# A hybrid encoder step: norms, rotation and transposes of latents and queries move into the input projection, and two delta tiles are loaded during attention

## The chip, the cores and the metric
The kernel runs on one core of one Trainium2 chip. The metric is the device time of one execution in microseconds (us); before the change its median is 2021.6 us over 3 runs (2019.99 to 2028.02). Engines are called by the profile's short names: PE (TensorE), PEld (its weight loads), DVE (VectorE), ACT (ScalarE), POOL (GpSimd), SP (SyncE, which only issues transfers here; SPq is its queue).

## The reference
One layer over 1024 prompt positions and 32 sample positions, with two parallel branches behind one input projection. The parts that the change touches are the second branch's norms and rotation, and where its and the first branch's inputs come from:

```
mod = c @ w_ada + b_ada                       # shift, scale, gate
h = rms(x, norm_gain) * (1 + scale) + shift
qkv, z_a, beta, alpha, q, ckv, kr, z_b, g_a, g_b = split(h @ w_in)
# branch a: short convolution, gated delta rule over 64-row chunks, state S
o_a, conv_new, s_new = deltanet(qkv, beta, alpha, conv_buf, s0)
# branch b: latent attention, 8 heads
q_nope = rms(q[..., :128], q_nope_norm);  q_rope = rope(rms(q[..., 128:], q_rope_norm), pos)
ckv_new = rms(ckv, kv_norm);              kr_new = rope(rms(kr, k_rope_norm), pos)
k_nope = rms((ckv_all @ w_uk) per head, k_nope_norm);  v = ckv_all @ w_uv
s = (q_nope . k_nope + q_rope . kr_all) * 192**-0.5, masked by blocks of 64;  o_b = softmax(s) @ v
u_a = o_a * silu(z_a);  u_b = o_b * silu(z_b)
y = x + gate * ((sigmoid(g_a) * (u_a @ w_o_dn) + sigmoid(g_b) * (u_b @ w_o_mla)) @ w_out)
```

All is 32-bit. The large products are made of three matmuls each: an operand is split into a high and a low part (HH and HL, WH and WL, UH and UL, LH and LL), and low x high, high x low and high x high are summed.

## The kernel before
Work is cut into tiles of 128 tokens: eight of the prompt and one of the 32 sample tokens, called tile 8; attention also has two tiles of cached latents. Stages follow each other, and at the end of each all engines meet (`meet`). Within a stage each engine works its own list in the order written, and semaphores order the engines among each other.

*Projection* (84 to 1046 us of the span, function `pe_pass01`, L1909). 73 chunks of 128 output columns. A chunk is 24 triples of matmuls (8 blocks of the inner dimension, 3 products, 3 parts of the tokens; L1964), and its result lies in three banks of the accumulator (PSUM); two chunks alternate in banks 0 to 5. ACT copies a finished chunk out (L1789 and others), for the 24 qkv chunks DVE convolves it (L2071, L2074), and SP stores it to memory. SP loads weights for two chunks at a time; ACT makes their high part (L1769), DVE their low part (L2061). `ORDER` is the order of the chunks.

Between the matmuls stand *side jobs* of the delta branch: transposes and small products in banks 6 and 7 (`pe_side`, L1976). Per tile: `kt` and `qt` (transposes of keys and queries, L1999), `kk` and `qk` (products of a tile, L2002), `vt` (values, L2006); per prompt tile `f1` to `f3` (L2010), which join the two halves of an inverse. The inverse of the 64-row blocks is eliminated column by column on DVE (L2123, L2126; Wraw and hf in the trace), and then that of the sample block (from L2130). All side jobs share banks 6 and 7, so one waits until the result of the one before has been read (`s_sr`, side_product_read). The table `side` gives each its place: number 2p stands after the fourth of chunk p's eight inner blocks, 2p+1 behind the chunk. The three engines that read the results have them in their lists at the same chunk.

*Latents* (1046 to 1253 us, `pe_latents`, L464). Per tile PE transposes the latent (tile latT) and the rotary key to token-major form (L416, L417); ACT squares, DVE computes the norm and the rotation (`dve_latent`, L546 to L565; tiles lat and kr); PE transposes back (L421, L422); ACT and DVE split into LH and LL (L508, `dve_lat_lo`). PE then multiplies the latent with the value and key weights (L433, 48 matmuls; the weights are split on the way into UH and UL, L520 and L606), keys are normalised (L582, tile kn), transposed (L440) and copied to kT (L514).

*Attention* (1253 to 1573 us). 9 query tiles of 8 heads: scores (L714 to L716), maximum (DVE, L873), exponential (ACT, L784), transposes of the probabilities (L727), product with the values (L739). In bank 7, small transposes (L700, four at a time): of the raw queries of the next tile (`qraw`, three jobs), of its normalised parts (`qsq`, two), of its rotated parts (`qrs`, two), and of the output (`on`, two). ACT copies and squares the raw queries (L770, L771), DVE computes the norms (`dve_q_norms`), POOL rotates (`pool_attention`, L813 to L823).

*Delta* (1573 to 1705 us). Over nine tiles in sequence the state is applied and updated (L1293); each tile loads six blocks of 512 KB (DQ, `load` in `sp_delta`, L1235) and a gate (ZA). Four tiles fit; the first loads are issued when the stage begins. *Branches* and *output* follow, to 2021.5.

Of the kernel before, what the change touches and what calls it, by code (L numbers as in the profile page):

```python
# [21 lines left out]
P = 128  # L22
D = 1024
# [11 lines left out]
NT = SEQ // P  # L35
TOK = SEQ + DEC
# [23 lines left out]
ORDER = list(range(8, 16)) + list(range(0, 8)) + [C_MISC] + list(range(16, C_MISC))  # L60
UNITS = [ORDER[n:n + 2] for n in range(0, 16, 2)] + [[C_MISC]] + [ORDER[n:n + 2] for n in range(17, NCHUNK, 2)]
# [37 lines left out]
def build(nc, a, o, scr, ctx):  # L99
# [76 lines left out]
    Pm = euf[HB:P, 512:1024].rearrange("p (h n) -> p h n", h=H)  # L176
    p1.close()
# [27 lines left out]
    s_av = sem("decay_vectors_loaded")  # L205
# [27 lines left out]
    s_edT = sem("edges_transposed")  # L233
    s_edc = sem("edge_rows_ready")
# [27 lines left out]
    NKT = NT + PAST // P + 1  # L262
# [3 lines left out]
    rotk = sb(p2, "rotk", [P, NT + 1, 2, ROPE])  # L266
# [4 lines left out]
    rotq = sb(p2, "rotq", [P, NT + 1, 2, ROPE])  # L271
# [5 lines left out]
    lat = sb(p2a, "lat", [P, KV])  # L277
    kr2 = sb(p2a, "kr2", [P, 2, ROPE])

    kvg = sb(p2a, "kvg", [P, KV])  # L280
    latT = sb(p2a, "latT", [P, KR + 1, P])
    gq = sb(p2a, "gq", [P, 2, ROPE])
    lst = sb(p2a, "lst", [P, 3, H + 2])
    lrt = sb(p2a, "lrt", [P, 2, ROPE])
    kn = sb(p2a, "kn", [P, H * HD])
    rot = kn[:, 0:(NT + 1) * ROPE].rearrange("p (t n) -> p t n", n=ROPE)
    Uraw = sb(p2a, "Uraw", [P, 2, KR, 256])
    ksq = Uraw[:, 0].rearrange("p a b -> p (a b)")
# [19 lines left out]
    ari = sb(p2b, "ari", [P, 4])
    p2b.close()
# [3 lines left out]
    s_tab = sem("mla_vectors_loaded")  # L313
    s_rot = sem("rotary_tables_ready")
# [5 lines left out]
    s_la = sem("latent_token_major")  # L320
# [18 lines left out]
    s_qe = sem("q_ready")  # L339
# [19 lines left out]
    def sp_latents(sp):  # L359
        sp_lraw(sp, 0, 0)  # L360
        for i in range(2, 8):
            if i == 2:
                sp.wait_ge(s_la, 1)
                sp_lraw(sp, 1, 1)
                sp_lout(sp, 0, P, o["new_ckv_prompt"][0, 0, 0:P], o["new_krope_prompt"][0, 0, 0:P])
            if i == 4:
                sp.wait_ge(s_la, 2)
                sp_lraw(sp, 2, 2)
                sp_lout(sp, 1, P, o["new_ckv_prompt"][0, 0, P:2 * P], o["new_krope_prompt"][0, 0, P:2 * P])
            sp.wait_ge(s_ul, i - 1)  # L370
            sp_w_u(sp, i)
        with sp.Fori(2, NT) as t:
            sp.wait_ge(s_la, t + 1)
            sp_lraw(sp, t + 1, t + 1)
            sp_lout(sp, t, P, o["new_ckv_prompt"][0, 0, bass.ds(t * P, P)], o["new_krope_prompt"][0, 0, bass.ds(t * P, P)])
        for i in range(PAST // P):

            sp.wait_ge(s_lb, NT + i)
            sp.wait_ge(s_lout, 32 * NT)
            sp.dma_start(lat[:, :], a["cache_ckv"][0, 0, i * P:(i + 1) * P]).then_inc(s_lca, 16)  # L380
            for d in range(2):
                sp.dma_start(kr2[:, d], a["cache_krope"][0, 0, i * P:(i + 1) * P]).then_inc(s_lca, 16)
# [9 lines left out]

    def sp_latents_early(sp):

        sp.dma_start(rot[:, :, :], a["rotary_tables"].rearrange("(t p) n -> p t n", p=P)).then_inc(s_tab, 16)
        sp.dma_start(kvg[:, :], a["kv_norm"].to_broadcast([P, KV])).then_inc(s_tab, 16)
        sp.dma_start(gq[:, 0], a["q_rope_norm"].to_broadcast([P, ROPE])).then_inc(s_tab, 16)
        sp.dma_start(gq[:, 1], a["k_rope_norm"].to_broadcast([P, ROPE])).then_inc(s_tab, 16)
        for i in range(2):
            sp_w_u(sp, i)  # L400

    def sp_lraw(sp, t, tile):
        sp.dma_start(latT[:, 0:KR], scr["proj"][C_CKV:C_CKV + KR, :, bass.ds(tile * P, P)].rearrange("c p n -> p c n")).then_inc(s_lraw, 16)
        sp.dma_start(latT[0:MISC, KR], scr["proj"][C_MISC, 0:MISC, bass.ds(tile * P, P)]).then_inc(s_lraw, 16)

    def sp_lout(sp, t, n, ckv, kr):
        sp.wait_ge(s_lat, t + 1)
        sp.dma_start(ckv, lat[0:n, :]).then_inc(s_lout, 16)
        sp.dma_start(kr, kr2[0:n, 0]).then_inc(s_lout, 16)


    def pe_lat_tokens(pe, t):

        pe.wait_ge(s_lraw, 32 * (t + 1))
        for c in range(KR):
            pe.transpose(PS[:, 0, c * P:(c + 1) * P], latT[:, c], ident)  # L416
        pe.transpose(PS[:, 1, 0:MISC], latT[0:MISC, KR], ident[0:MISC, 0:MISC]).then_inc(s_la, 1)  # L417

    def pe_lat_back(pe):
        for c in range(KR):  # L420
            pe.transpose(PS[:, 2, c * P:(c + 1) * P], lat[:, c * P:(c + 1) * P], ident)  # L421
        pe.transpose(PS[:, 3, 0:P], kr2[:, :, :].rearrange("p a b -> p (a b)"), ident).then_inc(s_lb, 1)  # L422

    def pe_up(pe, slot, j, bank, done, first=False, read=None):

        for half in range(2):
            if first:
                pe.wait_ge(s_ul, 4 * (1 - j) + 2 * half + 2)
            if read is not None:
                pe.wait_ge(s_kT, 2 * read - 1 + half)  # L430
            for r in range(KR):
                for l, u, begin in ((LL, UH, True), (LH, UL, False), (LH, UH, False)):
                    last = pe.matmul(PS[:, bank + half], l[:, slot, r], u[:, j, r, 512 * half:512 * half + 512],  # L433
                                     start=(r == 0 and begin), stop=(r == KR - 1 and l is LH and u is UH))
        last.then_inc(done, 1)

    def pe_keys_back(pe, t):
        pe.wait_ge(s_kn, t + 1)
        for h in range(H):
# [3 lines left out]
    def later(t):  # L443

        return not isinstance(t, int) or t > 0

    def latent_steps(eng, step):  # L450
        step(0, 0)
        with eng.Fori(0, (NT - 4) // 2) as i:
            step(2 * i + 1, 1)
            step(2 * i + 2, 0)
        for t in range(NT - 3, NKT):
# [1808 lines left out]
```

## Time and profile before
| | us |
|---|---|
| median of 3 runs | 2021.6 (2019.99 to 2028.02) |
| profiled execution | 2023.3 |
| its span | 2021.5 |
| mean granted clock of PE | 0.949 |
| PE busy | 1825.8 (90%) |
| DVE busy | 919.0 (45%) |
| ACT busy | 623.9 (31%) |
| POOL busy | 241.8 (12%) |

The span is the time from the first to the last recorded instruction; times below are counted from its start. PE's granted clock is the share of its full speed of 2.4 GHz; at 0.5 it runs at 1.2 GHz. Busy shares are averages over stages that differ much, so each stage is read by itself. In a timeline a row is a run of equal instructions: start, busy time, engine, line, operation, result and operands, number of them; in brackets how long the engine was idle before, and which instruction released it. Matmuls overlap, so that the start of the next row, and not the busy time, says how long one takes from PE's time.

### The profile page before, as it was taken

To read this page: it belongs to the slowest core of one execution; us is meant where nothing else is said; L and a number is where in the kernel's file an instruction comes from. 1 tells how busy PE (TensorE), PEld (TensorE's weight loads), DVE (VectorE), ACT (ScalarE), POOL (GpSimd) and SP (SyncE) were. 2 spreads that over 40 slices of the span, in tenths; PEclk is the share of its full clock that TensorE was granted. 3 is DMA by queue.
4 is the path that set the end of the run, shared out by engine and by line. 5 is a ranking of instruction groups with operands and counts; after the bars stand their busy time and mean duration, and the time that the engine had idled before them with its cause. 6 is when DMAs were issued, how large, how long until landed. Compare 5 with 4: busy or idle time off the path is not lost. (4 is left out here: it accounts for less than half of the span.)

```text
span 2021.5 us, 28732 instructions
## 1 busy us (share of the span) xinstructions
PE 1825.8 (90%) x11162; PEld 1671.7 (83%) x11162; DVE 919.0 (45%) x1850; ACT 623.9 (31%) x1177; POOL 241.8 (12%) x193
## 2 busy tenths in 40 slices
PE   6899999999999999999976986589999776999898
PEld 2699999999999899999975774467877675999887
DVE  0554444645442798300005643456564346342333
ACT  2322224544432421222103332344433234120110
POOL 0111111334443000000000000333111000000000
PEclk9899999999999999999987998699999787999899
DMA  9222223577886733444223101122110994533321
GB/s 324 82 89 101 95 85 100 167 198 229 223 224 176 222 114 130 124 136 122 89 88 104 42 26 34 46 63 74 38 48 27 343 340 147 182 116 104 103 85 68
DMA packets 225310, 258.01 MB, mean 128 GB/s; under 512 B 41745, under 2 KB 192318, under 8 KB 225052
## 3 DMA queue, kind: packets, MB, share of 16 engines
q1 hardware_dynamic: 223756, 251.80, 39.8%
q10 hardware_dynamic: 1264, 4.39, 0.6%
q8 instruction: 86, 1.41, 0.3%
q14 instruction: 44, 0.36, 0.1%
q0 software_dynamic: 160, 0.05, 0.0%
HBM read 164.33 MB, written 91.88 MB: 127 GB/s over the span
## 5 line engine op out<-in xcount | busy, mean ns | idle before, releaser
L1964 PE MATMUL PS<-HH,WL 128*128 128x352 f32 (+1 forms) x1752 | 387.3, 329 | 4.9 <-DVE mod L2089 4.9
L1964 PE MATMUL PS<-HH,WH 128*128 128x352 f32 (+1 forms) x1752 | 379.3, 324 | 0.0
L1964 PE MATMUL PS<-HL,WH 128*128 128x352 f32 (+1 forms) x1752 | 378.8, 324 | 0.0
L1964 PEld LDWEIGHTS PS<-HH,WL 128*128 128x128 f32 (+1 forms) x1752 | 296.6, 190 | 7.2 <-issue 5.0
L1964 PEld LDWEIGHTS PS<-HH,WH 128*128 128x128 f32 (+1 forms) x1752 | 301.5, 188 | 0.3
L1964 PEld LDWEIGHTS PS<-HL,WH 128*128 128x128 f32 (+1 forms) x1752 | 298.8, 188 | 0.2
L2061 DVE TENSOR_TENSOR WL<-Wraw,WH 128x2048 fp32r<-128x2048 f32 (+1 forms) x37 | 92.9, 2512 | 190.7 <-ACT WH L1769 190.3
L1789 ACT ACTIVATE R<-PS 128x1056 f32<-128x1056 f32 (+1 forms) x49 | 51.5, 1051 | 265.7 <-PE PS L1964 265.6
L813 POOL TENSOR_TENSOR qrr<-qtok,qst 128x512 f32<-128x512 f32 x9 | 10.4, 1157 | 812.5 <-DVEq L840 812.5
L2074 DVE SCALAR_TENSOR_TENSOR R<-R,colA 128x1059 f32<-128x1059 f32 x72 | 97.2, 1349 | 5.8 <-issue 0.4
L739 PE MATMUL PS<-V,pT 128*128 128x128 f32 (+1 forms) x624 | 87.1, 283 | 12.9 <-ACT pT L800 12.7
L739 PEld LDWEIGHTS PS<-V,pT 128*128 128x128 f32 (+1 forms) x624 | 78.1, 194 | 19.3 <-ACT pT L800 17.2
L784 ACT ACTIVATE pr<-PS,amx 128x128 f32<-128x128 f32 (+8 forms) x72 | 51.4, 714 | 135.9 <-DVE amx L873 135.8
L1127 PE MATMUL PS<-FH,VL 128*128 128x352 f32 x384 | 84.1, 327 | 4.2 <-DVE FL L1106 4.2
L433 PE MATMUL PS<-UH,LL 128*128 128x512 f32 x176 | 72.9, 414 | 16.4 <-DVE UL L606 11.3
L714 PE MATMUL PS<-kT,qT 128*128 128x512 f32 (+4 forms) x208 | 85.3, 493 | 1.0 <-DVEq L854 1.0
L1127 PE MATMUL PS<-FL,VH 128*128 128x352 f32 x384 | 83.5, 326 | 0.0
L1127 PE MATMUL PS<-FH,VH 128*128 128x352 f32 x384 | 83.4, 325 | 0.0
L2071 DVE TENSOR_SCALAR R<-R,colA 128x1059 f32<-128x1059 f32 x24 | 19.9, 830 | 138.8 <-ACT R L1783 138.8
L433 PE MATMUL PS<-UL,LH 128*128 128x512 f32 x176 | 71.0, 403 | 0.0
L433 PE MATMUL PS<-UH,LH 128*128 128x512 f32 x176 | 70.5, 401 | 0.0
L1127 PEld LDWEIGHTS PS<-FH,VL 128*128 128x128 f32 x384 | 66.1, 191 | 5.0 <-issue 5.0
(303 smaller groups left out, 2922.1 us busy)
## 6 DMA issues: line engine op xcount, KB each, us to landing
scratch_proj<-R SPq DMA_DIRECT2D x72, 576.0 KB, 3.3
Wraw<-in_w_in SPq DMA_DIRECT2D x36, 1024.0 KB, 6.8
Wraw<-in_w_ada SPq DMA_DIRECT2D x12, 1024.0 KB, 6.6
job<-scratch_proj SPq DMA_DIRECT2D x18, 512.0 KB, 6.5
fr<-scratch_u SPq DMA_DIRECT2D x16, 528.0 KB, 5.1
gr<-scratch_proj SPq DMA_DIRECT2D x16, 528.0 KB, 3.6
qraw<-scratch_proj SPq DMA_DIRECT2D x9, 768.0 KB, 5.6
R<-scratch_gcum SPq DMA_DIRECT2D x9, 512.0 KB, 5.2
```

Source lines behind the costliest of these rows:

```text
L433: last = pe.matmul(PS[:, bank + half], l[:, slot, r], u[:, j, r, 512 * half:512 * half + 512], start=(r == 0 and begin), stop=(r == KR - 1 ...
L714: pe.matmul(out, qT[:, i % 2, h], kT[:, h, c:c + w], start=True, stop=False)
L739: last = pe.matmul(PS[:, 6, (h % 4) * P:(h % 4 + 1) * P], pT[0:w, x % 2, k], V[0:w, base // P + k, h * HD:(h + 1) * HD], start=(k == 0), s ...
L784: act.activation(pr[:, x % 2, 0:n], scores_of(x), ACT.Exp, bias=amx[:, x % 2, 1:2], scale=SCALE, accum_out=ars[:, x // 4 % 2, x % 4:x % 4 ...
L813: pool.tensor_tensor(qrr[:, :, :], qtok[:, :, HD:QH], r, ALU.mult)
L1127: last = pe.matmul(PS[:, 3 * (n % 2) + b, 0:TB], w[:, l % 2, k, (n % 2) * P:(n % 2) * P + P], u[:, k, b * TB:(b + 1) * TB], start=(k == 0 ...
L1789: act.activation(stage[0:m, p % 2, 0:TOK].rearrange("p (b n) -> p b n", b=3), PS[0:m, b0:b0 + 3, 0:TB], f).then_inc(s_stage, 1)
L1964: last = pe.matmul(PS[0:m, 3 * (p % 2) + b, 0:TB], w[:, u % 2, k, j * P:j * P + m], x[:, k, b * TB:(b + 1) * TB], start=(k == 0 and first) ...
L2061: dve.tensor_tensor(WL[:, u % 2, :, 0:n], Wraw[:, u % 2, :, 0:n], WH[:, u % 2, :, 0:n].bitcast(F32), ALU.subtract).then_inc(s_wlo, 1)
L2071: dve.tensor_scalar(cv, x[:, 0:XW - 3], taps[0], None, ALU.mult)
L2074: last = dve.scalar_tensor_tensor(cv, x[:, i:i + XW - 3], taps[i], cv, ALU.mult, ALU.add)
```

## The change
The norms, rotations and transposes of latents and queries become side jobs of the projection, and their results go through scratch memory. New jobs: `lt` (five transposes to token-major; ACT squares, and DVE's `latent` computes norm and rotation from the accumulator and only then marks the banks as read), `lb` (five transposes back, ACT copies, SP stores to scratch latT and krT), `qa` and `qb` (8 and 4 transposes of raw queries), `qc` and `qd` (8 each of the normalised and rotated parts; stored to scratch qT and qrT), and `ed` (two transposes that stood behind the last chunk before). POOL rotates the queries in the projection (`rope`). The side table has four places per chunk in place of two; the jobs of before keep the odd places of the new count (after the fourth inner block and behind the chunk), `lt`, `lb`, `qa` to `qd` and `ed` take the even ones (after the second and the sixth).

The order of the chunks puts beta, alpha and the rotary key (C_MISC) at place 8 and latents and queries behind the values. Jobs of keys and queries start at chunk 20 (23 before), the elimination at chunk 40 with 19 chunks to spread over (43 and 11 before), and `f1` of tile 0 stands in chunk 60 (behind the middle of chunk 56 before).

The stage of latents only loads latT and krT, splits them and multiplies; the keys have two pairs of banks. Attention loads finished queries. In its second but last tile SP issues the loads of the delta stage's tiles 0 and 1 (`load_delta`), into memory that attention leaves free (DQhigh).

```diff
-ORDER = list(range(8, 16)) + list(range(0, 8)) + [C_MISC] + list(range(16, C_MISC))
+ORDER = list(range(8, 16)) + [C_MISC] + list(range(0, 8)) + list(range(16, 24)) + list(range(C_CKV, C_ZB)) \
+    + list(range(C_Q, C_CKV)) + list(range(C_ZA, C_Q)) + list(range(C_ZB, C_MISC))
...
-    S0 = 46
+    S0 = 40
+    def at(half_chunk):
+        return 2 * half_chunk + 1
...
-    W_INV, N_INV = 43, 11
-    F0 = 112
+    W_INV, N_INV = S0 // 2 + 20, 19
+    F0 = 120
+    L0, L_STEP, Q0, Q_STEP = 4 * 31, 6, 4 * 48, 10
+    for t in range(NKT):
+        if t <= NT:
+            side[L0 + L_STEP * t] = ("lt", t)
+        side[L0 + L_STEP * t + 4] = ("lb", t)
+    for t in range(NT + 1):
+        for i, kind in zip((0, 2, 6, 8), ("qa", "qb", "qc", "qd")):
+            side[Q0 + Q_STEP * t + i] = (kind, t)
+    side[4 * 29] = ("ed", 0)
...
-                if k == 3 and 2 * p in side:
-                    pe_side(pe, side[2 * p])
-            last.then_inc(s_chunk, 1)
-            if 2 * p + 1 in side:
-                pe_side(pe, side[2 * p + 1])
+                if k == KD - 1:
+                    last.then_inc(s_chunk, 1)
+                if k % 2 and 4 * p + k // 2 in side:
+                    pe_side(pe, side[4 * p + k // 2])
...
+        if kind == "lt":
+            pe.wait_ge(s_lraw, 32 * (t + 1))
+            for c in range(KR):
+                pe.transpose(PS[:, 6, c * P:(c + 1) * P], lraw[:, c], ident)
+            x = pe.transpose(PS[:, 7, 0:ROPE], lraw[0:ROPE, KR], ident[0:ROPE, 0:ROPE])
...
+    def latent(dve, t):
+        half = ROPE // 2
+        r = lst[:, 1]
+        dve.wait_ge(s_tab, 96)
+        dve.wait_ge(s_lsq, t + 1)
+        dve.tensor_scalar(lst[:, 0, 0:1], lst[:, 0, 0:1], 1.0 / KV, EPS, ALU.mult, ALU.add)
+        dve.tensor_scalar(lst[:, 0, 1:2], lst[:, 0, 1:2], 1.0 / ROPE, EPS, ALU.mult, ALU.add)
+        dve.drain()
+        rsqrt(dve, r, lst[:, 2], lst[:, 0])
+        if t:
+            dve.wait_ge(s_lout, 32 * t)
+        dve.scalar_tensor_tensor(lat, PS[:, 6], r[:, 0:1], kvg, ALU.mult, ALU.mult)
+        dve.scalar_tensor_tensor(lrt[:, 0], PS[:, 7, 0:ROPE], r[:, 1:2], gq[:, 1], ALU.mult, ALU.mult)
+        dve.drain()
+        cos, sin = rot[:, t, 0:half], rot[:, t, half:ROPE]
+        for lo in (0, half):
+            dve.tensor_tensor(lrt[:, 1, lo:lo + half], lrt[:, 0, lo:lo + half], cos, ALU.mult)
+            dve.tensor_tensor(lrt[:, 2, lo:lo + half], lrt[:, 0, half - lo:ROPE - lo], sin, ALU.mult)
+        dve.drain()
+        for d in range(2):
+            dve.tensor_tensor(kr2[:, d, 0:half], lrt[:, 1, 0:half], lrt[:, 2, 0:half], ALU.subtract)
+            dve.tensor_tensor(kr2[:, d, half:ROPE], lrt[:, 1, half:ROPE], lrt[:, 2, half:ROPE], ALU.add)
+        dve.drain().then_inc(s_lat, 1)
+        dve.sem_inc(s_sr, 1)
...
     def load_q(sp, i):
-        sp.dma_start(qraw[:, :], scr["proj"][C_Q:C_Q + 12, :, i * P:(i + 1) * P].rearrange("c p n -> p c n")).then_inc(s_qraw, 16)
+        if i >= 2:
+            sp.wait_ge(s_sc, H * (i - 1) if i > 2 else 1)
+        sp.dma_start(q_of(i), scr["qT"][i].rearrange("p (h n) -> p h n", h=H)).then_inc(s_ql[i % 2], 16)
+        sp.dma_start(qr_of(i).bitcast(F32), scr["qrT"][i].rearrange("p (h n) -> p h n", h=H)).then_inc(s_ql[i % 2], 16)
...
+            if i == NQ - 2:
+                for t in range(2):
+                    load_delta(sp, t)
...
-        load(0)
-        load(1)
         load_gate(0)
+        load_gate(1)
         for t in range(2, NSL):
-            load(t)
+            load_delta(sp, t)
```

PE's list in the projection, in the chunk where the first latent's transposes now stand. L1964 and, after the change, L1892 are the projection's matmuls; L2002 and L1926 are `qk` of a tile. Before, from one side job to the next:

```order
L2002 MATMUL PS<-R,job 128x128 [waits side_product_read]
L2002 MATMUL PS<-R,job 128x128 x7
L1964 MATMUL PS<-HH,WL 128x352 x3
L1964 MATMUL PS<-HL,WH 128x352 x3
L1964 MATMUL PS<-HH,WH 128x352 x3
L1964 MATMUL PS<-HH,WL 128x352 x3
L1964 MATMUL PS<-HL,WH 128x352 x3
L1964 MATMUL PS<-HH,WH 128x352 x3
L1964 MATMUL PS<-HH,WL 128x352 x3
```

After, L1938 and L1939 are the job `lt` of tile 0:

```order
L1938 MATMUL PS<-cst,R 128x128 [waits latent_raw_loaded,side_product_read]
L1938 MATMUL PS<-cst,R 128x128 x3
L1939 MATMUL PS<-cst,R 128x64
L1892 MATMUL PS<-HH,WL 128x352 x3
L1892 MATMUL PS<-HL,WH 128x352 x3
L1892 MATMUL PS<-HH,WH 128x352 x3
L1892 MATMUL PS<-HH,WL 128x352 x3
L1892 MATMUL PS<-HL,WH 128x352 x3
L1892 MATMUL PS<-HH,WH 128x352 x3
L1926 MATMUL PS<-R,job 128x128 [waits side_product_read]
L1926 MATMUL PS<-R,job 128x128 x7
```

Between a latent's transposes and the next job, which waits until they have been read, stand six triples; before, at least twelve stand between two jobs.

PE's list where attention begins (L433 and L440 are the last keys of the stage of latents, L700 the small transposes, L714 the first scores). Before:

```order
L440 MATMUL PS<-cst,kn 128x128 x7
L700 MATMUL PS<-cst,qraw 128x128 [waits q_raw_loaded,engines_through_a_pass]
L700 MATMUL PS<-cst,qraw 128x128 x3
L700 MATMUL PS<-cst,qraw 128x128 [waits q_raw_loaded,small_transposes_read]
L700 MATMUL PS<-cst,qraw 128x128 x3
L700 MATMUL PS<-cst,qraw 128x128 [waits q_raw_loaded,small_transposes_read]
L700 MATMUL PS<-cst,qraw 128x128 x3
L700 MATMUL PS<-cst,qsq 128x128 [waits q_normalised,small_transposes_read]
```

After (L413 the keys, L579 to L581 the scores):

```order
L413 MATMUL PS<-cst,kn 128x128 x7
L579 MATMUL PS<-kT,q 128x128 [waits q_loaded_0,engines_through_a_pass]
L580 MATMUL PS<-krL,q 128x128
L581 MATMUL PS<-krH,q 128x128
L579 MATMUL PS<-kT,q 128x128
```

The seven jobs of tile 0 and two of tile 1 that stood ahead of the first scores are gone; the first scores wait for a load.

## Rows read from the trace of the kernel before

**Rows 1.** Windows by stage: us, busy PE, PEld, DVE, ACT, POOL, clock, DMA, GB/s

```profile
84.00:1046.00 962.00, 941.00 (x6093) 928.83 (x6094) 433.32 (x605) 301.70 (x451) 166.73 (x117) 0.99 0.46 141
1046.00:1253.00 207.00, 155.97 (x721) 125.75 (x720) 105.38 (x377) 61.62 (x113) 0.00 (x0) 0.90 0.19 59
1281.00:1573.00 292.00, 260.29 (x1640) 212.06 (x1639) 165.28 (x439) 124.38 (x279) 61.94 (x56) 0.96 0.18 50
1573.00:1705.00 132.00, 101.21 (x792) 96.52 (x792) 63.37 (x235) 49.68 (x234) 0.00 (x0) 0.82 0.84 290
```

**Rows 2.** Timeline of ACT, last chunks (start, busy, engine, operation, idle before)

```profile
1046.51 1.05 ACT L1789 ACTIVATE R<-PS 128x1056 f32<-128x1056 f32 x1 [10.60 <-PE PS L1964]
```

**Rows 3.** Timeline of PE, start of attention

```profile
1253.13 1.12 PE L700 MATMUL PS<-cst,qraw 128*128 128x128 f32 x4 [1.39 <-ACTq L355]
...
1280.74 0.63 PE L714 MATMUL PS<-kT,qT 128*128 128x128 f32 x2
```

**Rows 4.** Timeline of PE, a stalled side job and the next one

```profile
665.28 1.97 PE L2006 MATMUL PS<-cst,job 128*128 128x128 f32 x8 [3.81 <-ACT job L1869]
...
674.32 1.04 PE L2006 MATMUL PS<-cst,job 128*128 128x128 f32 x8
...
675.11 0.73 PE L1964 MATMUL PS<-HH,WL 128*128 128x352 f32 x3
```

**Rows 5.** Windows behind that stalled job

```profile
666.00:670.00 4.00, 4.00 (x17) 4.00 (x16) 2.78 (x5) 3.20 (x9) 0.00 (x0) 0.50 0.90 266
672.00:676.00 4.00, 4.00 (x29) 3.99 (x28) 3.48 (x8) 1.31 (x2) 0.00 (x0) 1.00 0.44 125
```

**Rows 6.** Timeline of PE and DVE, first latent's norm

```profile
1067.07 0.22 DVE L565 TENSOR_TENSOR kr<-lrt 128x64 f32<-128x64 f32 x1
...
1067.34 1.12 PE L421 MATMUL PS<-cst,lat 128*128 128x128 f32 x4 [5.89 <-DVE kr L565]
```

**Rows 7.** Timeline of DVE and PE, end of the inverse

```profile
798.01 0.09 DVE L2130 MEMSET hf<- 8x32 f32 x1 [0.19 <-issue]
...
828.39 0.61 PE L2010 MATMUL PS<-cst,R 64*64 64x64 f32 x8 [1.18 <-DMA R<-scratch_nl]
```

**Rows 8.** Waits of PE, 84 to 1046 (us in total, times, longest)

```profile
PE PS L1999 <- DMA R<-scratch_proj: 6.5, 6, 1.7
...
PE PS L2002 <- DVE dcy L2152: 4.2, 1, 4.2
```

**Rows 9.** Timeline of DVE, three taps of a convolution

```profile
392.80 6.11 DVE L2074 SCALAR_TENSOR_TENSOR R<-R,colA 128x1059 f32<-128x1059 f32 x3
```

**Rows 10.** Page, groups of instructions: busy, mean ns

```profile
L2074 DVE SCALAR_TENSOR_TENSOR R<-R,colA 128x1059 f32<-128x1059 f32 x72 | 97.2, 1349 | 5.8 <-issue 0.4
```

**Rows 11.** Timeline of PE, latents

```profile
1073.12 0.77 PE L433 MATMUL PS<-UH,LL 128*128 128x512 f32 x1 [3.46 <-DVE UL L606]
...
1105.34 0.60 PE L421 MATMUL PS<-cst,lat 128*128 128x128 f32 x4
...
1133.69 0.60 PE L421 MATMUL PS<-cst,lat 128*128 128x128 f32 x4
```

**Rows 12.** Timeline of PE and DVE, heads and ends of attention tiles

```profile
1310.72 0.60 PE L714 MATMUL PS<-kT,qT 128*128 128x256 f32 x2
...
1312.13 0.60 PE L714 MATMUL PS<-kT,qT 128*128 128x256 f32 x2
...
1468.33 1.02 PE L714 MATMUL PS<-kT,qT 128*128 128x512 f32 x2
...
1472.97 1.02 PE L714 MATMUL PS<-kT,qT 128*128 128x512 f32 x2
...
1548.86 0.69 DVE L889 TENSOR_TENSOR on<-PS,ari 128x512 f32<-128x512 f32 x1
...
1567.19 0.69 DVE L889 TENSOR_TENSOR on<-PS,ari 128x512 f32<-128x512 f32 x1
```

**Rows 13.** Timeline of PE, start of the delta stage

```profile
1582.51 5.46 PE L1293 MATMUL PS<-S,DQ 128*128 128x128 f32 x24 [13.40 <-DMA DQ<-scratch_at]
```

More of the change, by code:

```diff
@@ L406, in sp_lout @@
[L406 to L422, printed above, removed]
@@ L424, in pe_up, with sp_latents @@
-    def pe_up(pe, slot, j, bank, done, first=False, read=None):
+        for t in range(2):
+            sp_latent(sp, t)
+    def sp_latents(sp):
+        for i in range(2, 8):
+            sp.wait_ge(s_ul, i - 1)
+            sp_w_u(sp, i)
+        sp.dma_start(krT[:, :], scr["krT"]).then_inc(s_krl, 16)
+        for t in range(2, NKT):
+            sp_latent(sp, t)
+        sp.wait_ge(s_ll, 3)
+        load_q(sp, 0)
+    def pe_up(pe, t, j, bank, done):
         for half in range(2):
-            if first:
+            if t == 0:
@@ L428, in pe_up @@
                 pe.wait_ge(s_ul, 4 * (1 - j) + 2 * half + 2)
-            if read is not None:
-                pe.wait_ge(s_kT, 2 * read - 1 + half)
             for r in range(KR):
                 for l, u, begin in ((LL, UH, True), (LH, UL, False), (LH, UH, False)):
-                    last = pe.matmul(PS[:, bank + half], l[:, slot, r], u[:, j, r, 512 * half:512 * half + 512],
+                    last = pe.matmul(PS[:, bank + half], l[:, t % 2, r], u[:, j, r, 512 * half:512 * half + 512],
@@ L441, in pe_keys_back @@
         last.then_inc(s_kt, 1)
[L443 to L455, printed above, removed]
-            step(t, t % 2)
-    def made(t):
-        if not isinstance(t, int) or t + 2 < NT:
-            return t + 2
-        return NT if t == NT else None
-    def pe_latents(pe):
-        pe_lat_tokens(pe, 0)
-        pe.wait_ge(s_lat, 1)
-        pe_lat_back(pe)
-        pe_lat_tokens(pe, 1)
-        def step(t, slot):
+    def pe_latents(pe):
+        for t in range(NKT):
@@ L471, in step @@
             pe.wait_ge(s_ll, t + 1)
-            if later(t):
+            if t:
                 pe.wait_ge(s_vv, t)
-            pe_up(pe, slot, 1, 6, s_vp, first=not later(t))
-            if not isinstance(t, int) or t + 1 < NKT:
-                if isinstance(t, int) and NT <= t + 1 < NKT - 1:
-                    pe.wait_ge(s_lca, 48 * (t + 2 - NT))
-                else:
-                    pe.wait_ge(s_lat, t + 2 if not isinstance(t, int) or t + 1 < NT else NT + 1)
-                pe_lat_back(pe)
@@ L743, in pe_attention @@
     def pe_attention(pe):
-        for job in jobs[-1, LATE]:
-            pe_job(pe, job)
         pe_scores(pe, 0)
@@ L787, in act_attention @@
     def act_attention(act):
-        for job in jobs[-1, LATE]:
-            act_job(act, job)
         act_exp(act, 0)
@@ L793, in act_attention @@
                 act_exp(act, x + 1)
-            for job in jobs.get((x, EARLY), []):
-                act_job(act, job)
             nk = min(4, len(keys_of(x // H)[2]))
@@ L875, in dve_attention @@
     def dve_attention(dve):
-        for job in jobs[-1, LATE]:
-            dve_job(dve, job)
         dve_max(dve, 0)
@@ L2101, in dve_pass01 @@
                 dve_decay(dve, dve_steps[w])
-            if 2 * w in side:
-                dve_side(dve, side[2 * w])
+            for i in range(2):
+                if 4 * w + i in side:
+                    dve_side(dve, side[4 * w + i])
             if w - 1 in periods:
```

654 lines of the change are left out of this document (332 added, 322 removed).

## The prediction

> **What bounds the kernel now.** I read the busy time by stage first, then each stage's own timeline. In the first stage, 84 to 1046 us, TensorE is busy for 941 of 962 us at a granted clock of 0.99 [rows 1]: whatever is put into this stage costs TensorE time. Late in it, where no side job stands between the matmuls, ScalarE picks up finished chunks 11.65 us apart, 10.60 idle and 1.05 busy [rows 2]; 73 such chunks would be 850 us, so side jobs and the waits they bring are about 110 of the 962. In the other three stages TensorE is idle for 51 of 207, 32 of 292 and 31 of 132 us [rows 1], and between the stages of latents and of attention lie 28 us in which it does little but wait: the first query transposes start at 1253.13 and the first scores at 1280.74 [rows 3]. So the change carries work out of stages that wait for a chain of small steps into one that is full. Whether it pays is decided by how much of the chains comes along as waiting of TensorE in front of the next side job.
>
> **The change, first what it adds to the projection.** *Transposes.* Latents bring 9 x 5 and 11 x 5 of them, queries 9 x (8 + 4 + 8 + 8), together 352. Eight cost TensorE 0.79 us start to start (674.32 to 675.11 [rows 4]); with the start of the matmul behind them I take 0.107 each, so +38.
>
> *The latents' normalisation.* All side jobs share two banks of the accumulator, and each waits until the one before has been read. A latent's transposes are released only when VectorE has finished its whole norm and rotation. In the profile TensorE idles 5.89 us from the end of the transposes to that of this chain [rows 6]. The new form does the rotation in eight small steps in place of two fused and two plain ones; some 1 us more, an estimate from the 0.22 us that the last such step takes [rows 6]. That makes about 6.9 us. The next side job stands six triples of matmuls further on, and a triple starts every 0.485 us (a chunk's 24 in 11.65 [rows 2]), so 2.91 us are covered. For all nine latents a job of keys, queries or values is that next one, so at least 4.0 us of waiting each. VectorE and ScalarE work their lists in order and also serve the chunk (splits, evacuation) there: I add 1.4 us for that, 5.4 in all. Behind the stuck side job stands the projection itself, since TensorE takes its matmuls in order. On top comes the clock: after 3.81 us of idleness the next eight transposes took 1.97 us busy in place of 1.04 [rows 4]; the granted clock from 666 to 670 was 0.50, that is 1.2 GHz, and 1.00 again from 672 on [rows 5]. Some 4 us at half speed are 2 us besides the wait. I take these 2, and 0.6 for the first value tile, which already waits for a store and now also follows a latent. 9 x 8 = +72. Bounds: 9 x 4 = 36 if the queues are empty and the clock holds; 9 x 12 = 108 if each chain also queues behind one split and one reduction.
> The Trainium skill ("TensorE: Matmul & The Clock Gate", section "HAM oscillation — how this bites in real kernels") says that an idle stretch that comes back at every step of a loop lets the clock fall anew at each step. One row here agrees, with 3.81 us of idleness; by the rule all nine waits pay, which is the 2 us that I took, and without it the term would be 54.
>
> *The inverse.* Elimination of the 64-column blocks is squeezed into chunks 40 to 59, and the first job that uses its result moves from chunk 56 to 60. The last block's elimination, the store and the load take 30.4 us (798.01 to the waiting job at 828.39 [rows 7], idle 1.18 us there). Before, the distance in the program was two and a half chunks; now it is one and a half, some 19 us with the jobs between, and the chain starts behind a split of the weights, some 5 us into its chunk. 5.4 + 30.4 - 19.2 = 17 us of waiting, 2.5 for the clock: +19.5 (between 5, if chunks there are longer, and 30).
>
> *Convolution under the key and query jobs.* These start three chunks earlier and now meet convolved chunks in three periods instead of one. Today's only wait of that sort is 4.2 us [rows 8], some 6 with its slow clock; two smaller ones could come and this one go, so I take nothing (bounds -6 and +10). The cover is the chunk's 11.65 us of matmuls over VectorE's taps, 6.11 us for three at their slowest [rows 9]; without it each period would cost its own wait. The queries' jobs are released by copies on ScalarE or VectorE of about the size of an evacuation (1.05 us [rows 2]) or of two, under the 2.91 us to the next job: nothing, or 9 us if one per tile queues behind an evacuation. Of the six waits for key loads, 6.5 us together [rows 8], most fall in stretches that now wait for something else: -4. SyncE's queue gets the loads and stores of latents and queries, and its waits for a latent's norm stand ahead of chunk stores and weight loads; weights come for two chunks at a time, 23 us ahead, which hides a wait of 7: nothing, or up to 10 where two such waits follow each other. Sum of this stage: 38 + 72 + 19.5 - 4 = +125, bounds +85 and +170.
>
> **What it takes out.** *Latents.* The first up-projection starts at 1073.12 behind 27 us of loads, transposes and norms [rows 2, 11]; values of the second tile end at 1105.34. After, weights and ready latents are loaded at once; what stays is the pipeline of weight loads and splits: -20 (between -10 and -27). A step lasts 14.2 us (two of them from 1105.34 to 1133.69 [rows 11]), of which 48 matmuls and the keys' transposes are about 11.8; two further transposes and the waits for key norms go, as the keys' banks are doubled: ten steps at 2.4, -24. With 1 at the end, -45. *The lead into attention*: 1253.13 to 1280.74 [rows 3] becomes one load already in place: -27. Together -72.
>
> *Attention.* Undisturbed heads show what a tile needs: 1.41 us in tile 1 (two key blocks, 1310.72 to 1312.13) and 4.64 in tile 6 (seven, 1468.33 to 1472.97) [rows 12]. A line through these, not under 1.4, gives 24.8 us for one head of each of eight tiles, 199 for eight heads. The ninth tile, with no queries left to prepare, has 18.3 us from 1548.86 to 1567.19 [rows 12]. With two small output jobs a tile and 6 us at both ends that is 230 of today's 292: -62. Some waits in the short tiles will stay, so I take -57. From below: only the transposes, 224 x 0.107 = -24. The two delta tiles' 6.3 MB are issued ahead of tile 7's gates, in heads that last 8 x 5.3 us by the same line, with few other transfers: nothing, or 10 if the last gates and stores queue behind them.
>
> *Delta.* TensorE's first 13.40 us, a wait for loads [rows 13], go. It is busy for 101 of the stage's 132 us, and the DMA engines for 84% of it at 290 GB/s [rows 1]; at that rate the 6.3 MB are 22 us of transfers that no longer stand ahead of the gates and the later tiles, so the later waits shrink too. I take -28 (TensorE alone would allow -31; -10 if the third tile then comes late in the first one's place).
>
> **Sum.** 125 - 72 - 57 - 28 = -32. The profiled execution lasts 2023.3 us, its span 2021.5, so about 1991; the median of the runs shown lies 1.7 lower, so 1990 is the forecast.
>
> **The rivals.** *Side jobs cost little* (chance 0.18). TensorE has other matmuls for 2.9 us, and jobs on even places may leave room. If each latent costs 4 us, the inverse 5, the stage grows by 38 + 36 + 5 - 4 = 75, and 75 - 157 = -82 gives 1940; against it speak the shared banks and the 5.89 us [rows 6].
> *No change* (0.15). Attention stays bound by small steps: if only 35 of 57 us come, and 15 of 28 in the delta stage, -122 against +125: 2025. For it speaks that the short tiles wait for ScalarE, against it the clean heads.
> *Slower, by VectorE's queue in chunks 20 to 60* (0.16). Where GpSimd works, VectorE's three taps took 6.11 us, 2.04 each, against a mean of 1.349 [rows 9, 10]. The rotation of nine query tiles moves onto GpSimd in this stage, and convolutions meet more key periods. If thereby each latent chain is late by 5 us more and the inverse by 10, the stage grows by 125 + 55 = 180: 2045. It decides from where the stage grows by more than the 157 that the rest gives back; measurably slower from about 167.
> The Trainium skill ("SBUF — State Buffer", section "Who interferes with whom") has it that a VectorE instruction with two inputs in SBUF and a GpSimd one that reads SBUF hold off each other wholly. Rows 9 and 10 agree in direction, with 0.7 us a tap; by that rule elimination steps under a rotation stand still, which is this rival.
>
> **Chances.** The forecast's own case, 1965 to 2011, has 0.51. Below 2011, with 0.5% (10 us) being what a measurement of this kernel can tell from no change: 0.51 + 0.18 less a little, 0.68; within: 0.16; slower: 0.16. The range goes from 1948, which cuts the best part of the first rival, to 2032, which cuts the slower one: 1948 to 2032.
>
> **What would show it.** In the changed profile: TensorE idle 4 to 7 us before the job right behind each latent's transposes, released by VectorE, and clock below 0.9 there; a wait of about 17 us before the first use of the inverse; the projection stage near 1085 us long; latent steps of 11.8 us; scores within 2 us of the stage's begin; tile 1 of attention 13 us; delta's first matmul at once, its stage near 104 us. The forecast is wrong if the projection stage is under 1050 or over 1115 us long, or attention over 250.

## The result and the profile after
The changed kernel takes 2049.31 us (2048.48 to 2049.99, 4 runs) against 2024.81 (2019.99 to 2029.88, 4 runs) for the kernel before: ratio 1.0121, 95% interval 1.0091 to 1.015. It is slower by 1.2%, where 1990 us were forecast; the time lies outside the range. The profiled execution's span is 2047.2 us, 25.7 more than before.

The two traces divide that by landmarks: the last chunk's evacuation, the first scores, the last transposes of attention, the end.

| stretch | before | after | difference | forecast |
|---|---|---|---|---|
| start to last evacuation | 1046.5 | 1212.3 | +165.8 | +125 |
| to first scores | 234.2 | 163.6 | -70.7 | -72 |
| to attention's last transposes | 287.3 | 234.5 | -52.8 | -57 |
| delta, branches, output | 453.5 | 436.8 | -16.7 | -28 |

The windows of the changed kernel by stage, as in [rows 1] (us; busy PE, PEld, DVE, ACT, POOL; granted clock; DMA share; GB/s):

```profile
84.00:1212.00 1128.00, 1007.83 (x6448) 987.67 (x6448) 559.58 (x965) 351.92 (x552) 252.80 (x207) 0.95 0.47 143
1212.00:1375.50 163.50, 138.12 (x618) 113.20 (x616) 67.06 (x174) 49.77 (x54) 0.00 (x0) 0.92 0.18 58
1376.00:1611.00 235.00, 227.03 (x1424) 185.57 (x1424) 111.35 (x293) 90.28 (x217) 0.00 (x0) 0.98 0.32 103
1611.00:1732.00 121.00, 100.82 (x792) 96.07 (x792) 64.55 (x236) 49.69 (x234) 0.00 (x0) 0.85 0.79 266
```

Outside the projection most of what was expected came: in attention PE is busy for 227 of 235 us, and the first scores stand 1.24 us behind the last job of the latents' stage, where [rows 3] had 28 us. Delta's first matmul waits 4.43 us for VectorE, where [rows 13] had 13.40 us for loads. Both on PE's timeline (start, busy, engine, line, operation, in brackets the idle time before and what ended it):

```profile
1372.63 1.97 PE L413 MATMUL PS<-cst,kn 128*128 128x128 f32 x8 [5.71 <-DVE kn L488]
1375.84 0.80 PE L579 MATMUL PS<-kT,q 128*128 128x128 f32 x2 [1.24 <-ACTq L368]
```

```profile
1615.42 5.46 PE L1081 MATMUL PS<-S,DQhigh 128*128 128x128 f32 x24 [4.43 <-DVE S L1161]
```

In the projection PE's idle time rose from 21 to 120 us and the clock fell from 0.99 to 0.95. PE's waits there (line that waits, engine and line that releases: us in total, times, longest):

```profile
PE PS L1963 <- DVE modr L2130: 24.7, 1, 24.7
PE PS L1923 <- DVEq L2167: 20.0, 2, 14.6
PE PS L1926 <- DVEq L2167: 17.7, 4, 7.3
PE PS L1930 <- DVEq L2167: 14.7, 3, 5.8
PE PS L1959 <- POOL R L1607: 14.6, 3, 5.1
PE PS L1923 <- DMA R<-scratch_proj: 8.3, 3, 3.7
PE PS L1892 <- DVE mod L2042: 4.9, 1, 4.9
```

L2167 is the end of a latent's norm. The jobs that wait for it are transposes of keys and queries (L1923), products of a tile (L1926) and transposes of values (L1930). L1963 is `f1`, L1959 `qd`, L2130 VectorE's copy of a `qd`, L1607 the end of a rotation. All nine jobs behind a latent waited, 20.0 + 17.7 + 14.7 = 52.4 us. Two of them, one wait for a rotation, and the wait ahead of `f1`, on PE's timeline:

```profile
543.76 3.78 PE L1926 MATMUL PS<-job 128*128 128x128 f32 x16 [7.27 <-DVEq L2167]
```

```profile
619.99 1.97 PE L1923 MATMUL PS<-cst,R 128*128 128x128 f32 x8 [14.62 <-DVEq L2167]
```

```profile
854.07 1.94 PE L1959 MATMUL PS<-cst,R 128*128 128x128 f32 x8 [5.11 <-POOL R L1607]
```

```profile
1026.78 1.06 PE L1963 MATMUL PS<-cst,R 64*64 64x64 f32 x8 [24.65 <-DVE modr L2130]
```

The clock does what [rows 5] showed: in the wait of 14.62 us it stands at 0.50, that is 1.2 GHz, and behind it it is still 0.50 for four us of full work.

```profile
612.00:619.90 7.90, 0.00 (x0) 0.00 (x0) 7.13 (x17) 0.00 (x0) 4.73 (x3) 0.50 0.50 199
620.00:624.00 4.00, 4.00 (x16) 4.00 (x17) 0.96 (x1) 1.01 (x1) 0.00 (x0) 0.50 0.48 148
624.00:628.00 4.00, 4.00 (x25) 4.00 (x24) 0.26 (x1) 0.00 (x0) 0.00 (x0) 0.93 0.00 0
```

I then counted PE's time in the projection from the two timelines row by row: idle time, and the time from one row's start to the next less the next one's idle time, for the matmuls of chunks and for side jobs apart.

| PE in the projection, us | before | after | difference | forecast |
|---|---|---|---|---|
| new side jobs | 0 | 39.0 | +39.0 | +38 |
| idle behind latents | 0 | 52.4 | +52.4 | +54 |
| idle ahead of `f1` | 1.2 | 24.7 | +23.5 | +17 |
| idle for rotations | 0 | 14.6 | +14.6 | 0 |
| other idle | 19.4 | 26.7 | +7.3 | -4 |
| old side jobs | 75.5 | 84.0 | +8.5 | |
| matmuls of chunks | 855.5 | 875.5 | +20.0 | |
| the last two (slow clock, restarts) | | | +28.5 | +20.5 |

The old side jobs and the matmuls of chunks are the same instructions before and after, so what they lost is put down to the clock and to the start of a triple behind one more job.

Three more rows of the changed kernel bear on `f1`, which needs two things: the blocks of the inverse, loaded from memory, and banks 6 and 7, which a copy of a `qd` must have read. They are the first step of the sample block's elimination, the issue of the last load that `f1` needs (it landed 3.3 us later, at 1025.5), and the copy:

```profile
991.63 0.09 DVE L2086 MEMSET hf<- 8x32 f32 x1 [0.19 <-issue]
1022.22 0.63 SPq L1377 DMA_DIRECT2D R<-scratch_nl  x1
1025.49 1.23 DVE L2130 COPY modr<-PS 128x1024 f32<-128x1024 f32 x1 [0.19 <-issue]
```

PE came to `f1` at 1002.1 (1026.78 less 24.65). Load and copy both stand behind the elimination, and the copy ended last, 1.2 us behind the load.

### The profile page after: what moved, and what is told of

Same layout as the page of the kernel before. It is cut to its first block and busy times, and to the rows that moved or that the text cites. A ratio compares the mean times of both kernels' runs of the same rounds, so it can differ in the third digit from the quotient of the medians.

```text
span 2047.2 us, 28652 instructions
## 1 busy us (share of the span) xinstructions
PE 1830.2 (89%) x11162; PEld 1682.2 (82%) x11162; DVE 946.3 (46%) x1845; ACT 621.6 (30%) x1146; POOL 256.8 (13%) x220
## 5 line engine op out<-in xcount | busy, mean ns | idle before, releaser
L1892 PE MATMUL PS<-HH,WL 128*128 128x352 f32 (+1 forms) x1752 | 398.9, 337 | 4.9 <-DVE mod L2042 4.9
L1892 PE MATMUL PS<-HL,WH 128*128 128x352 f32 (+1 forms) x1752 | 382.5, 327 | 0.0
L1892 PE MATMUL PS<-HH,WH 128*128 128x352 f32 (+1 forms) x1752 | 381.6, 326 | 0.0
L1892 PEld LDWEIGHTS PS<-HH,WL 128*128 128x128 f32 (+1 forms) x1752 | 299.7, 194 | 7.9 <-issue 5.1
L1892 PEld LDWEIGHTS PS<-HH,WH 128*128 128x128 f32 (+1 forms) x1752 | 303.7, 190 | 0.3
L1892 PEld LDWEIGHTS PS<-HL,WH 128*128 128x128 f32 (+1 forms) x1752 | 303.0, 191 | 0.2
L2014 DVE TENSOR_TENSOR WL<-Wraw,WH 128x2048 fp32r<-128x2048 f32 (+1 forms) x37 | 88.4, 2390 | 98.6 <-ACT WH L1673 97.3
L579 PE MATMUL PS<-kT,qT 128*128 128x512 f32 (+3 forms) x192 | 79.9, 498 | 0.0
L2024 DVE TENSOR_SCALAR R<-R,colA 128x1059 f32<-128x1059 f32 x24 | 21.1, 880 | 120.4 <-ACT R L1687 119.8
L1673 ACT ACTIVATE WH<-Wraw 128x2048 fp32r<-128x2048 f32 (+1 forms) x37 | 69.8, 1889 | 2.8 <-issue 2.7
```

What stands on the lines that cost most here:

```text
L579: pe.matmul(out, q_of(i)[:, h], kT[:, h, c:c + w], start=True, stop=False)
L1673: act.activation(WH[:, u % 2, :, 0:n], Wraw[:, u % 2, :, 0:n], ACT.Copy).then_inc(s_whi, 1)
L1892: last = pe.matmul(PS[0:m, 3 * (p % 2) + b, 0:TB], w[:, u % 2, k, j * P:j * P + m], x[:, k, b * TB:(b + 1) * TB], start=(k == 0 and first) ...
L2014: dve.tensor_tensor(WL[:, u % 2, :, 0:n], Wraw[:, u % 2, :, 0:n], WH[:, u % 2, :, 0:n].bitcast(F32), ALU.subtract).then_inc(s_wlo, 1)
```

## The experiments
All kernels are timed against the kernel before on the same chip; differences between experiments are read from these ratios, at 2027 us for the kernel before. The changed kernel's ratio of 1.0121 is 2051.5 there. Two theories: W, that each new wait is paid in full and returns its time when it is taken away; Q, that VectorE's or ScalarE's list is the bound and the next job waits instead.

| kernel | median, us | ratio to before | 95% interval |
|---|---|---|---|
| changed | 2049.31 | 1.0121 | 1.0091 to 1.015 |
| latents released early | 2011.12 | 0.9919 | 0.9899 to 0.9938 |
| sample block spread | 2027.29 | 0.9998 | 0.9988 to 1.0008 |
| `qd` later | 2047.27 | 1.0104 | 1.0084 to 1.0124 |
| these three | 1990.66 | 0.9811 | 0.9795 to 0.9827 |
| and `qd` copied by ScalarE | 1979.45 | 0.9762 | 0.9745 to 0.9779 |
| no rotation | 2031.89 | one run | |
| no preloading | 2070.21 | 1.0219 | 1.0192 to 1.0246 |
| four edits, gates first | 1965.64 | 0.9697 | 0.9681 to 0.9714 |

**Latents released early.**
```diff
 if kind == "lt":
+    if t:
+        act.wait_ge(s_lat, t)
     act.drain()
-    act.activation(ljunk, PS[:, 6], ACT.Square, accum_out=lst[:, 0, 0:1])
+    act.activation(ljunk, PS[:, 6], ACT.Copy)
+    act.activation(lrt[:, 0], PS[:, 7, 0:ROPE], ACT.Copy)
+    act.activation(PS[:, 6], PS[:, 6], ACT.Square, accum_out=lst[:, 0, 0:1])
...
+    act.drain().then_inc(s_sr, 1)
...
-dve.scalar_tensor_tensor(lat, PS[:, 6], r[:, 0:1], kvg, ALU.mult, ALU.mult)
+dve.scalar_tensor_tensor(lat, ljunk, r[:, 0:1], kvg, ALU.mult, ALU.mult)
...
-        dve.sem_inc(s_sr, 1)
```


> The latent's transposes are copied out of the accumulator by ScalarE (with the squares taken in place), and the banks count as read after that; norm and rotation on VectorE then work from the copy. Theory W (each new wait of TensorE in the projection is paid in full, with slow clock behind it): the nine waits, 52.4 us in the changed kernel, fall below 10, and the time falls by 50 to 65 us to about 1990. Rival Q (VectorE's and ScalarE's lists are the bound, so the next job waits instead): less than 20 us are saved.

It saves 2.0%, some 41 us: less than W's 50, twice Q's 20. The nine waits are gone from PE's waits. The first two lines are the waits for `f1` and for rotations, as before; the other three have grown:

```profile
PE PS L1968 <- DVE modr L2135: 24.3, 1, 24.3
PE PS L1964 <- POOL R L1607: 14.9, 3, 5.4
PE PS L1928 <- DMA R<-scratch_proj: 11.1, 4, 3.9
PE PS L1928 <- DVE dcy L2113: 10.4, 2, 8.0
PE PS L1928 <- ACT R L1792: 7.3, 1, 7.3
```

L1928 are transposes of keys and queries; 8.0 of the 10.4 us are one job, whose reduction on VectorE now stands behind a latent's norm. So W holds for about four fifths (41 of the 52.4 us), and Q for the rest.

**The sample block's elimination spread.**
```diff
...
             for j in inverse_columns(w):
                 eliminate(dve, Xt, Xtmp, HB, j)
+            if W_INV < w <= W_INV + 15:
+                for j in (2 * (w - W_INV) - 1, 2 * (w - W_INV)):
+                    eliminate(dve, Xs, Xtmp, DEC, j)
...
-        for j in range(1, DEC - 1):
-            eliminate(dve, Xs, Xtmp, DEC, j)
```


> The sample block's elimination, 26 us in one piece in chunk 59, is spread over chunks 41 to 55, two columns each. W: the 24.65 us wait ahead of the first f1 falls below 3 and the time by 22 to 28 us to about 2024. Q: the 26 us only move, norms of latents and queries come later and TensorE waits for them; less than 10 us are saved.

As W expected: 1.2%, some 25 us, and level with the kernel before. PE's wait ahead of `f1` is 1.8 us, for its load:

```profile
PE PS L1963 <- DMA R<-scratch_nl: 1.8, 1, 1.8
```

So the 24.7 us hung on the sample block, which stood ahead of both things that `f1` needs. Behind it came the load, which alone would have made PE wait 23.4 us, and the copy of `qd` (L2130), which added the last 1.2.

**`qd` three chunks behind the queries' last raw job.**
```diff
-        for i, kind in zip((0, 2, 6, 8), ("qa", "qb", "qc", "qd")):
+        for i, kind in zip((0, 2, 6, 14), ("qa", "qb", "qc", "qd")):
...
+            if kind == "qa" and t:
+                act.wait_ge(s_qrr, t)
...
+            if i:
+                pool.wait_ge(s_sd, turns["qd", i - 1] + 1)
             pool.tensor_copy(qrs[:, :, 0], x)
```


> The job qd stands 12 places behind the raw queries' last job in place of 6, so GpSimd has three chunks for the rotation. W: its three waits, 14.6 us, go with some 6 us of slow clock: 15 to 21 us less, about 2031. Q: the slow rotation holds the next query tile's jobs instead: under 7 us less.

No change that these runs can tell (1.0104 against 1.0121, the intervals overlap). The time is Q's, the mechanism is not: no job waits for a rotation any more, but the 14.6 us come back as 12.5, because the next job waits for VectorE's copy of `qd`, which at its new place stands behind eliminations and norms. And `f1` still waits, with no copy of a `qd` ahead of it now, for its load alone:

```profile
PE PS L1967 <- DMA R<-scratch_nl: 23.9, 1, 23.9
...
PE PS L1959 <- DVE modr L2134: 12.5, 3, 8.0
```

**The three together, then `qd` copied by ScalarE.**


> All three edits. W: the savings add up, 90 to 110 us, time 1940 to 1960, below the kernel before by 3 to 4%, projection stage near 1030 us. Q: VectorE's list is the bound once the waits are gone: above 2000.

3.1%, some 63 us against 69 for the three alone: they add up less a tenth. The time falls below the kernel before and below Q's 2000, but to 1991 and not to W's 1960. The largest wait left is 20.5 us for VectorE's copy of `qd` (the profiled execution is the longest of five, 2000.7 us; the others took 1989 to 1991):

```profile
PE PS L1964 <- DVE modr L2140: 20.5, 4, 12.5
```

```diff
-        if kind == "qd":
...
-            dve.tensor_copy(qrTs.rearrange("p (b n) -> p b n", n=512), PS[:, 6:8]).then_inc(s_sr, 1)
...
+        if kind == "qd":
...
+            act.activation(qrTs.rearrange("p (b n) -> p b n", n=512), PS[:, 6:8], ACT.Copy).then_inc(s_sr, 1)
```


> The three edits together, and the copy of qd out of the accumulator done by ScalarE, which has no elimination in its list. Theory W': a wait returned its time only where the engine that releases it was not itself held by another list; in the run with three edits 22 us wait for VectorE's copy of qd behind eliminations. With the copy on ScalarE these fall below 4 and the time by 20 to 28 us against that run, to about 1966. Rival Q: the slow rotation on GpSimd holds the queries at the next place; under 10 us less.

It saves 0.5%, some 10 us, half of what was expected and at Q's bound; the two traced executions lie 18 us apart, since the one with three edits was a long one. Q's mechanism is not what shows. The copy's waits are gone; 6.9 us come back as one wait for a query's norm on VectorE (L2190), which now stands behind the spread eliminations:

```profile
PE PS L1970 <- DVE R L2190: 6.9, 1, 6.9
```

**No rotation of the queries.**
```diff
-            pool.tensor_tensor(x, x, gq[:, 0:1].to_broadcast([P, H, ROPE]), ALU.mult)
-            pool.drain()
-            for lo in (0, half):
-                pool.tensor_tensor(c[:, :, lo:lo + half], x[:, :, lo:lo + half], cos, ALU.mult)
-                pool.tensor_tensor(qrx[:, :, lo:lo + half], x[:, :, half - lo:ROPE - lo], sin, ALU.mult)
...
-            pool.tensor_tensor(x[:, :, 0:half], c[:, :, 0:half], qrx[:, :, 0:half], ALU.subtract)
-            pool.tensor_tensor(x[:, :, half:ROPE], c[:, :, half:ROPE], qrx[:, :, half:ROPE], ALU.add)
-            pool.drain()
             pool.tensor_copy(qrs[:, :, 0], x)
```


> GpSimd leaves out the gain and the rotation of the queries: of its ten instructions per tile the norm's product, the copy and the last difference remain. If two engines hold each other off (contention): the eliminations beside it return from some 1.55 us to 1.15 a step, the three waits for the rotation (14.6 us) go, and GpSimd's remaining three need less than 5 us. If GpSimd is late only because VectorE's norms are late: the waits shrink by the left-out time alone, and elimination steps stay at 1.55.

Contention is shown. Elimination steps of the same size on VectorE (128x980), in the changed kernel beside the rotation, and in this one after GpSimd is done:

```profile
845.62 1.56 DVE L2079 TENSOR_TENSOR hf<-Wraw 128x980 f32<-128x980 f32 x1
847.26 1.56 DVE L2082 TENSOR_TENSOR Wraw<-Wraw,hf 128x980 f32<-128x980 f32 x1
```

```profile
850.85 1.18 DVE L2070 TENSOR_TENSOR hf<-Wraw 128x980 f32<-128x980 f32 x1
852.11 1.18 DVE L2073 TENSOR_TENSOR Wraw<-Wraw,hf 128x980 f32<-128x980 f32 x1
```

GpSimd's side of it in the changed kernel, the same instruction for the first query tile and for the sixth, when the eliminations are over:

```profile
842.83 1.68 POOL L1600 TENSOR_TENSOR R<-job,rot 128x256 f32<-128x256 f32 x1
...
846.11 1.67 POOL L1600 TENSOR_TENSOR R<-job,rot 128x256 f32<-128x256 f32 x1
```

```profile
1051.14 0.74 POOL L1600 TENSOR_TENSOR R<-job,rot 128x256 f32<-128x256 f32 x1
```

So 1.56 us fall to 1.18 on VectorE and 1.67 to 0.74 on GpSimd; side by side, each engine gets through one step every 1.64 us. A tile's rotation takes 17.1 us beside the large eliminations (836.84 to 853.92) and 10.0 without any (1047.02 to 1057.04). From the start of the first rotation to PE's arrival at its `qd` (854.07 less 5.11) are 12.1 us: room for 10.0, not for 17.1. Only the first three tiles, beside the large eliminations, made PE wait.

Without the rotation no job waits for it. GpSimd's remaining three instructions take 5.9 us for the first tile, more than the 5 expected, and under 5 for the next two. The wait ahead of `f1` falls from 24.7 to 21.1 us: the sample block's elimination, too, ran beside a rotation. From its first step to the issue of the loads for `f1` the trace shows 26.2 us here, 29.3 in the changed kernel and 25.6 in the kernel before. The one run took 2031.9 us, 1.0024 of the kernel before, so some 20 us less than the changed kernel; no saving had been forecast.

**No preloading.**
```diff
-            if i == NQ - 2:
-                for t in range(2):
-                    load_delta(sp, t)
...
+        load_delta(sp, 0)
+        load_delta(sp, 1)
         load_gate(0)
-        load_gate(1)
...
+        load_gate(1)
```


> The changed kernel with the first two delta tiles loaded when the delta stage begins, as before. The stage's gain in the changed kernel is 16.7 us by the two traces (437 in place of 454 us from the last attention transposes to the end). If preloading is all of it: 15 to 18 us slower than the changed kernel, about 2066, first delta matmul some 14 us after the last transposes. If the preload also costs attention by its transfers, the loss is under 12, and tile 7 of attention is shorter by some us.

1.0% slower, some 20 us, and by its trace the last stretch is 452.8 us in place of 436.8, the 16 that were expected of it; the projection, whose program is the same, is 4 us longer in that trace, which was not followed. The first delta matmul again waits:

```profile
1628.48 5.17 PE L1080 MATMUL PS<-S,DQhigh 128*128 128x128 f32 x24 [14.18 <-DMA DQhigh<-scratch_at]
```

The preload costs attention nothing that shows: its stretch is 234.5 us with it and 234.3 without.

**Gates ahead of blocks.**
```diff
+            if t >= 2:
+                store_u(t - 2)
+                load_gate(t)
             if t + NSL <= NT:
                 load_delta(sp, t + NSL)
...
-            if t >= 2:
-                store_u(t - 2)
-                load_gate(t)
```


> The kernel with four edits, and in the delta stage a tile's gate is loaded ahead of the next tile's six blocks. In the changed kernel VectorE waits 8.2 us for two gates, and TensorE 4.2 and 3.0 us behind it with slow clock. If the gates' place in the queue is the cause: these go, 7 to 10 us less than the kernel with four edits, about 1957. If the full transfer rate is the cause: the wait moves to the blocks, under 4 us less.

0.65% less than with four edits, 13 us. The two traced executions lie 17 us apart: 6.1 of that is in the delta stage (122.1 to 116.0 us from the last transposes of attention to the branches) and 9 in the projection, whose instructions are the same in both (the granted clock from 500 to 700 us is 0.94 here and 0.92 there). What sets that off wasn't followed, so the gates' part is 6 rather than 13, between the rival's 4 and the 7 expected. Their place in the queue was part of the cause: VectorE's waits for gates fall to half and do not go. With four edits and with the gates first:

```profile
DVE UA L1184 <- DMA ZA<-scratch_proj: 9.1, 2, 5.1
```

```profile
DVE UA L1184 <- DMA ZA<-scratch_proj: 4.3, 2, 4.0
```

This kernel is 3.0% faster than the one before and 4.2% faster than the changed one.

## Why the prediction was wrong, step by step
- *The sum went wrong in its first term*, the projection's +125. Measured: +166, 41 more, of which the rotations are 14.6, other idle time 11, the clock 8 and the inverse 6.5; the rest gave back 140 and not 157. These 41 and 17 are the 58 us between the forecast of -32 and the +25.7 of the traces. The change loses from where the projection grows by what the rest gives back; that was put at 157 and lay at 140. The term's own upper bound of 170 held. The prediction's own sign of being wrong, a projection over 1115 us, came: 1128.
- *Transposes*: right, 39.0 against 38.
- *Latents' waits*: right in mechanism and place, and releasing the banks early took them away. That the sum fits, 52.4 us against 54, is in part luck: eight of the nine were 3.4 to 7.3 us, 4.7 on average where 6 had been taken, and the ninth was 14.62. Some 8 us of that one are the slower rival's mechanism: GpSimd's products for the delta branch held up four small VectorE steps (rows in the last section).
- *Slow clock*: 28.5 us against 20.5. By an estimate, summed from the granted clock of the two traces outside PE's waits, what is lost against full speed rose from 6.5 to 31.5 us, so 25 of the 28.5 are the clock. Behind the latents' waits 16.5 us are lost, where 18 had been taken, and behind `f1` 2.0. Behind the rotations' waits, which had not been counted, it is 6.1, most of what was missing. Not all nine latents' waits paid: behind one of 3.40 us, which ends at 704.93, the clock stayed at 1.00:

```profile
705.00:709.00 4.00, 4.00 (x28) 4.00 (x29) 2.95 (x10) 2.17 (x8) 0.00 (x0) 1.00 0.01 2
```

- *The inverse*: 24.7 against 17. The chain was the right one, the last block's elimination, the store and the load, and the spread of that block returned the time; its lengths were not right. From its first step to the landing of the load were 33.9 us (991.63 to 1025.5) and not 30.4, about 3 of them because elimination steps ran beside a rotation. PE came to `f1` 10.5 us after that first step, where 13.8 had been reckoned (19.2 less 5.4). The last 1.2 us were the copy of a `qd`, a job of the very change, queued on VectorE behind the same block and not thought of.
- *Key loads*, taken at -4: the waits for them did not shrink, 8.3 us where [rows 8] had 6.5. The rest of the other idle time lies in waits of up to 4 us each and was not followed.
- *The queries' jobs, taken at nothing*: the step that failed most. Each was compared with its own release (a copy of one or two us), and not with the rotation that `qd` waits for. 14.6 us of waiting and its slow clock came of it. The rotation's length was not worked out at all, though the trace of before has it, 8.4 us for a tile (1265.22 to 1273.62):

```profile
1265.22 2.07 POOL L813 TENSOR_TENSOR qrr<-qtok,qst 128x512 f32<-128x512 f32 x1 [623.33 <-DVEq L840]
...
1272.36 1.26 POOL L823 TENSOR_TENSOR qrs<-qrr,qrs 128x512 fp32r<-128x512 f32 x1
```

That length alone would still have fitted into the 12.1 us ahead of `qd`. What made PE wait was that beside eliminations it grew to 17.1. Rows for that, too, stood in the trace of before [rows 9, 10], and were used in the rival alone.
- *Latents' stage and lead*: -70.7 against -72. *Attention*: -52.8 against -57, as the clean heads said.
- *Delta*: -16.7 against -28. The preload gives 16, as the run without it shows; the first matmul still came 4.43 us late, the starvation later in the stage stayed, and the run with gates first took 6 us of it away. The estimate had let nearly all of PE's idle time go: 104 us were named for the stage, and it took 121.
- *The rival that came true* was the slower one, 2045 us against 2049, but only in part by its price. The inverse came 7.7 us later than reckoned, where it was priced at 10, and not all of that by contention. Latents were not late by 5 us more each, 45 in all; one was late by 8. The rotation's own waits, 14.6 us, had no price in it.

That VectorE and GpSimd hold each other up is what the Trainium skill states ("SBUF — State Buffer", section "Who interferes with whom"). The rows without rotation agree: 1.56 us fall to 1.18. But elimination steps under a rotation did not stand still, as the prediction had read the rule; they took a third longer. Nor is this contention the whole of the miss: without the rotation the time is still 1.0024 of the kernel before, where the forecast had it 1.6% below.

Not settled: the 7.3 us of other idle time, the 3.5 of the 28.5 us that are not the clock, and the 9 us of the projection between the last two kernels. None was tried apart.

## What to carry to other kernels
Work that is moved beside a full engine costs its own time there and every wait of that engine for its release: list, for each moved job, who releases it and what stands ahead of it on that engine's list at that place, and not only how long the release takes. If a norm needs the accumulator only as its source, copy it out first and release the banks. And where two engines read the same memory in two-operand steps, use the rows in which both were busy.

## What was not expected of the hardware
A VectorE step does not need to be large to be held: in the changed kernel, steps of two elements per partition took 2.15 to 2.23 us beside GpSimd's products and 0.16 between them; a difference of 32 elements took 2.25 (0.18 elsewhere in the same chain).

```profile
607.46 2.15 DVE L93 TENSOR_TENSOR lst<-lst 128x2 f32<-128x2 f32 x1
609.69 0.16 DVE L95 SCALAR_TENSOR_TENSOR lst<-lst 128x2 f32<-128x2 f32 x1
609.92 2.19 DVE L97 SCALAR_TENSOR_TENSOR lst<-lst 128x2 f32<-128x2 f32 x1
612.18 2.23 DVE L93 TENSOR_TENSOR lst<-lst 128x2 f32<-128x2 f32 x1
...
617.26 2.25 DVE L2164 TENSOR_TENSOR R<-R 128x32 f32<-128x32 f32 x1
```

GpSimd in the same stretch:

```profile
607.26 2.34 POOL L1575 TENSOR_TENSOR hf<-hf,cst 128x1024 f32<-128x1024 f32 x1
609.75 2.34 POOL L1577 TENSOR_TENSOR hf<-hf,cst 128x1024 f32<-128x1024 f32 x1 [0.16 <-issue]
612.05 2.34 POOL L1583 TENSOR_TENSOR modr<-job,R 128x1024 f32<-128x1024 f32 x1
```

The first three held steps end within 0.02 us of a GpSimd instruction's end (607.26 + 2.34 = 609.60 and 607.46 + 2.15 = 609.61).
